# Hybrid decoder trunk on eight cores: the adaLN product in two halves, keys projected ahead of the shift, attention steps of unequal length

## The chip, the cores and the metric

The kernel runs on the 8 cores of one Trainium2 chip, one batch row per core; the cores do the same work on different data and don't talk to each other. The metric is device time in microseconds (us) of the slowest core. The kernel before takes 3247.32 us (median of 3 runs, 3246.97 to 3247.74).

## The reference, cut to what matters

One layer with two parallel mixers on the same input h, for D = S = 2048. Per core:

```
mod = silu(c) @ w_ada + b_ada ; shift, scale, gate = split(mod, 3)
h = rmsnorm(x) * gain * (1 + scale) + shift            # [2048 tokens, 2048]
a_u, a_v, a_z, q, k, v, z, g_a, g_b = split(h @ w_in)  # nine blocks of 2048 columns
y_a = gelu(a_u) * (causal 128x128 mixing of layernorm(gelu(a_v))) * silu(a_z)
for each of 8 heads: two causal softmax maps p0, p1 with ALiBi; o = (p0 - lam * p1) @ v
y_b = rmsnorm(o) * silu(z)
m = sigmoid(g_a) * (y_a @ w_a) + sigmoid(g_b) * (y_b @ w_b)
out = rmsnorm(x + gate * (m @ w_out))
```

The scores of a row go through a softmax. A vector added to all keys of a head adds the same number to every score of a row, and the softmax drops it.

## The kernel before, in words

Everything is one program of five hand-written instruction streams (TensorE, VectorE, ScalarE, GpSimd, and SyncE, which issues most DMAs), which wait for each other by semaphores. h is kept transposed in on-chip memory (`hT`: four blocks of 512 tokens, `tb`, each of 16 pieces of 128 channels, `k`). A **group** is one product of 16 matmuls, [128 x 128] by [128 x 512], summed over k in one PSUM bank: 128 output channels by 512 tokens (Q, K, gates), or 128 tokens by 256 channels of V beside 256 of z ("VZ"). Weights come through two buffers (`ring`, "slabs" of 512 columns, cast to bf16 by GpSimd's DMA queue), in the order of the list `jobs`.

In order of time:

- **Start.** SyncE loads w_ada's first 4096 columns (shift and scale) in 16 pieces of 128 rows (2 MB each, four buffers), with tiles of x between them. VectorE casts one half of each piece (line 1096) and ScalarE the other (928); TensorE multiplies each with silu(c), 32 one-column matmuls (666). x is squared on ScalarE (921) and scaled on VectorE (1089), its row factor comes from GpSimd (551). Only when all 16 pieces are summed is the modulation made, and x's tiles are turned by TensorE (`quad`, 680), multiplied and shifted on the way to hT (1127, 938). 16 groups (K and Q of head 0) go with that.
- **Attention**, 8 heads of 16 steps. Step s (head h, row block t = 0 to 15 of 128 tokens) has on TensorE the scores of both maps over t + 1 key blocks (735), two groups of projections (703, 707) cut into its eight slots, and the product with V of step s - 2 (`weigh`, 747, slot 3). VectorE adds ALiBi (1153), finds the row extreme (1157), combines the two maps of step s - 1 (1169) and normalizes the output of step s - 2 (1190); ScalarE takes the exponents (987), copies groups out of PSUM (950 to 965) and squares outputs (995); GpSimd makes the silu gain of z (560 to 566), 1/rms (581 to 586) and issues the next slab in 16 small parts. SyncE turns the combined map by a DMA transpose (435). A head's groups: 16 VZ in steps 0 to 7, then K and Q of the next head. In the last head 16 groups of gate g_a take that place, and 16 more follow it.
- **V** (line 785, a_v with its layernorm), **A** (823 and 832, a_u, a_z and the mixing), **G** (857: the other 96 gate groups, with 8 products for the adaLN gate, 844, spread between), **M** (876, 884: both branch products and the merge), **O** (896: output product, residual, last norm). At the border of two stages TensorE waits until all banks of the stage before are read.

The order of all this is written out in loops over `groups`, `jobs` and the step s. A step takes the same two groups whatever its length:

```
    def step_groups(s):
        return list(range(16 + 2 * s, 18 + 2 * s)) if s < NR else []
```

## Time and profile before

| what | value |
|---|---|
| runs | 3246.97, 3247.32, 3247.74 us |
| the profiled execution's own time | 3246.8 us |
| its span on the slowest core (first to last instruction) | 3245.3 us |
| spans of the eight cores | 3232.0 to 3245.3 us, granted clock 0.991 to 0.993 |
| TensorE busy | 2985.0 us, 92% |
| VectorE, ScalarE, GpSimd busy | 1334.9, 998.7, 838.0 us |

The page is of the slowest core. In the 40 slices of its second part TensorE's digit is 0, 1, 7 in the first three and 9 nearly everywhere after; VectorE has its 6 to 9 in the slices of attention. The chain of waits spends 73% on TensorE, 8% on DMA, 6% on GpSimd, 5% on VectorE. Busy times of TensorE are modelled: matmuls are pipelined, so the mean of a single one (379 ns) is longer than the pace at which they follow each other.

### The profile page before, as it was taken

The numbers are of one execution on the slowest core, as the hardware profiler recorded it, in microseconds if no ns is written. First come the engines' busy times: TensorE is split into PE (matmuls) and PEld (weight loads), VectorE is DVE, ScalarE is ACT, GpSimd is POOL, SyncE is SP. The second block draws the span as 40 slices with busy tenths as digits, with TensorE's granted clock in tenths as the row PEclk, the third lists the DMA queues.
The fourth block names the chain that finished last, engine by engine and source line by source line (L and its number), as shares of the span: only waits on it lengthen the run. The fifth ranks groups of instructions, "written<-read, shape, count | busy, mean of one in ns | idle before, by whom it ended". The sixth has DMA issues, their size and how long they took to land.

```text
span 3245.3 us, 43801 instructions; the slowest of 8 cores (3232.0 to 3245.3 us)
## 1 busy us (share of the span) xinstructions
PE 2985.0 (92%) x15180; PEld 1430.0 (44%) x15180; DVE 1334.9 (41%) x1759; ACT 998.7 (31%) x1879; POOL 838.0 (26%) x1235
## 2 busy tenths in 40 slices
PE   0179999999999999989999999998999999999998
PEld 0144444444444444444444444443444444444443
DVE  1234969687786869691003222221000021212233
ACT  2353444444454444441225333331111100000011
POOL 0006272736455463610000000000000022222343
PEclk9989999999999999999999999999999999999999
DMA  9953544445444544345224242427663935356862
GB/s 284 290 119 45 75 64 78 71 71 79 71 77 67 79 67 78 68 86 114 30 35 47 43 72 46 65 53 175 116 116 80 202 83 104 80 105 120 208 218 116
DMA packets 433878, 324.33 MB, mean 100 GB/s; under 512 B 190464, under 2 KB 411008, under 8 KB 425088
## 3 DMA queue, kind: packets, MB, share of 16 engines
q0 software_dynamic: 185136, 109.10, 27.2%
q1 hardware_dynamic: 248528, 212.44, 23.1%
q8 instruction: 127, 2.08, 0.3%
q14 instruction: 87, 0.71, 0.1%
HBM read 329.89 MB, written 56.62 MB: 119 GB/s over the span
## 4 chain that ended last, share of the span: by engine, by line
PE 73%; DMA 8%; POOL 6%; issue 5%; DVE 5%; SPq 1%; ACT 1%; POOLq 0%; DVEq 0%; ACTq 0%
PE psall L823 14%; PE psall L707 12%; PE psall L857 9%; PE psall L896 7%; PE psall L785 7%; PE psall L876 7%; PE psall L884 7%; PE psall L703 4%; DMA wch<-w_ada 3%; PE psall L747 3%; PE psall L735 3%; DVE Sb L1153 2%; DMA wT<-Sb 2%; DMA xt<-x 1%; POOL tz L562 1%
## 5 line engine op out<-in xcount | busy, mean ns | idle before, releaser
L707 PE MATMUL psall<-hT,ring 128*128 128x512 bf16 x2560 | 640.7, 381 | 18.0 <-DVE hT L1127 11.7
L703 PE MATMUL psall<-ring,hT 128*128 128x512 bf16 x2048 | 485.0, 383 | 0.1
L823 PE MATMUL psall<-hT,ring 128*128 128x512 bf16 x2048 | 447.3, 379 | 1.1 <-ACT XY L1031 1.1
L707 PEld LDWEIGHTS psall<-hT,ring 128*128 128x128 bf16 x2560 | 246.7, 98 | 288.4 <-issue 24.0
L1153 DVE SCALAR_TENSOR_TENSOR Sb<-dist,psall 128x1024 f32<-128x1024 f32 (+7 forms) x384 | 336.8, 904 | 84.8 <-PE psall L735 48.6
L987 ACT ACTIVATE Sb<-Sb,nm 128x128 bf16<-128x128 f32 (+15 forms) x256 | 308.6, 1205 | 170.5 <-DVE nm L1157 169.6
L857 PE MATMUL psall<-hT,ring 128*128 128x512 bf16 x1536 | 337.4, 382 | 10.4 <-DVE scbB L1266 5.5
L1157 DVE TENSOR_REDUCE nm<-Sb 128x1 f32<-128x128 f32 (+15 forms) x256 | 329.3, 1286 | 27.1 <-DVE Sb L1153 0.9
L823 PEld LDWEIGHTS psall<-hT,ring 128*128 128x128 bf16 x2048 | 199.0, 98 | 235.7 <-issue 1.6
L703 PEld LDWEIGHTS psall<-ring,hT 128*128 128x128 bf16 x2048 | 200.3, 99 | 224.7 <-issue 7.6
L735 PE MATMUL psall<-kT,qT 128*128 128x512 bf16 (+3 forms) x640 | 222.5, 348 | 39.0 <-DVE Sb L1153 38.9
L857 PEld LDWEIGHTS psall<-hT,ring 128*128 128x128 bf16 x1536 | 151.1, 98 | 193.4 <-issue 16.8
L876 PE MATMUL psall<-ya,ring 128*128 128x512 bf16 x1024 | 231.5, 379 | 1.2 <-ACT gst L1071 1.2
L884 PE MATMUL psall<-yb,ring 128*128 128x512 bf16 x1024 | 231.5, 379 | 0.0
L1078 ACT ACTIVATE junk<-xo 128x2048 bf16<-128x2048 f32 x16 | 30.6, 1911 | 637.3 <-POOL xo L642 637.3
L785 PE MATMUL psall<-ring,hT 128*128 128x512 bf16 x1024 | 221.5, 379 | 1.2 <-ACT gft L958 1.2
L1169 DVE SCALAR_TENSOR_TENSOR Sb<-Sb,rr,Sb 128x128 bf16<-128x128 bf16 (+15 forms) x128 | 184.9, 1445 | 15.1 <-DVE rr L1166 0.7
L1254 DVE SCALAR_TENSOR_TENSOR svb<-psall,lng_s,C2T 128x512 f32<-128x512 f32 x64 | 47.9, 748 | 315.8 <-PE psall L832 315.8
L581 POOL TENSOR_SCALAR var<-ssq 128x1 f32<-128x1 f32 x128 | 26.9, 210 | 535.6 <-ACT sqj L995 532.1
L747 PE MATMUL psall<-V,wT 128*128 128x256 bf16 x1088 | 141.3, 275 | 26.0 <-DMA wT<-Sb 19.5
L1281 DVE TENSOR_TENSOR t<-psall,sg 128x512 f32<-128x512 f32 x64 | 44.3, 692 | 272.1 <-PE psall L876 160.4
L785 PEld LDWEIGHTS psall<-ring,hT 128*128 128x128 bf16 x1024 | 100.1, 98 | 122.4 <-issue 2.2
(113 smaller groups left out, 2873.7 us busy)
## 6 DMA issues: line engine op xcount, KB each, us to landing
wch<-w_ada SPq DMA_DIRECT2D x16, 2048.0 KB, 31.9
ring<-w_in POOLq DMA_DIRECT2D x224, 128.0 KB, 3.8
ring<-w_in POOLq DMA_DIRECT2D x20, 1024.0 KB, 19.8
ring<-w_in POOLq DMA_DIRECT2D x10, 2048.0 KB, 17.8
xt<-x SPq DMA_DIRECT2D x16, 1024.0 KB, 21.4
sg<-sgT SPq DMA_DIRECT2D x64, 256.0 KB, 4.3
xo<-x SPq DMA_DIRECT2D x16, 1024.0 KB, 6.7
y<-xo SPq DMA_DIRECT2D x16, 1024.0 KB, 6.6
```

The costliest lines, as they stand in the source:

```text
L703: ins = pe.matmul(p_, lhsT=hT[:, tb, k, r * 128:(r + 1) * 128], rhs=sl[:, k, :], start=(k == 0), stop=(k == DC - 1))
L707: ins = pe.matmul(p_, lhsT=sl[:, k, off:off + 128], rhs=hT[:, gr[3], k, :], start=(k == 0), stop=(k == DC - 1))
L735: ins = pe.matmul(ps[2 + 2 * (p % 2) + b % 2][:, 0:n], lhsT=qT[:, c, tt * 128:(tt + 1) * 128], rhs=kT[h % 2][:, c, 512 * b:512 * b + n], s ...
L747: ins = pe.matmul(ps[6 + R % 2][:, 0:256], lhsT=wT[R % 2][:, j * 128:(j + 1) * 128], rhs=V[h % 2][:, j, :], start=(j == 0), stop=(j == tt))
L785: ins = pe.matmul(ps[gq % 6], lhsT=hT[:, tt // 4, k, (tt % 4) * 128:(tt % 4 + 1) * 128], rhs=slab[n % 2][:, k, :], start=(k == 0), stop=(k ...
L823: ins = pe.matmul(p_, lhsT=slab[n % 2][:, k, off:off + 128], rhs=hT[:, 2 * hf + q % 2, k, :], start=(k == 0), stop=(k == DC - 1))
L857: ins = pe.matmul(ps[gq % 7], lhsT=slab[n % 2][:, k, jj * 128:(jj + 1) * 128], rhs=hT[:, tb, k, :], start=(k == 0), stop=(k == DC - 1))
L876: ins = pe.matmul(ps[2 * (u % 4)], lhsT=slab[n % 2][:, k, jj * 128:(jj + 1) * 128], rhs=ya_s[tb][:, k, :], start=(k == 0), stop=(k == DC - 1))
L884: ins = pe.matmul(ps[2 * (u % 4) + 1], lhsT=slab[n % 2][:, k, 256 + jj * 128:256 + (jj + 1) * 128], rhs=yb_s[tb][:, k, :], start=(k == 0), ...
L987: act.activation(out=Eb[i][c][:, 0:n], in_=Sb[i][c][:, 0:n], func=AF.Exp, scale=-1.0, bias=nm[:, i, c:c + 1], accum_out=lsum[:, i, c:c + 1 ...
L1153: dve.scalar_tensor_tensor(out=Sb[i][c][:, 1024 * b:1024 * b + n], in0=dist[:, x0:x0 + n], scalar=slopes[h], in1=two[:, 0:n], op0=ALU.mult ...
L1157: dve.tensor_reduce(out=nm[:, i, c:c + 1], in_=Sb[i][c][:, 0:(tt + 1) * 128], axis=AX.X, op=ALU.min).then_inc(s_min, 1)
```

## The change

- **w_ada in 32 pieces** of 512 rows by 512 columns (1 MB, runs of 2 KB), the 16 of the scale half first. Each is cast whole, even ones on VectorE, odd ones on ScalarE, and summed by 16 one-column matmuls (`ada`). After each four pieces a quarter of the scale is done, and four channel pieces of token block 0 are turned, multiplied and used at once. SyncE's order is: x tiles 0 to 3, the scale half, x tiles 4 to 15, the shift half. x has four buffers, the scaled x two of four tiles each; GpSimd issues the first key slab in four parts before anything else.
- **Keys of heads 0 to 3** (32 groups) are projected from h without the shift (the softmax drops the difference). Those of heads 2 and 3 are stored to memory (`kS`) by DMAs that ScalarE issues, and loaded back at the start of heads 1 and 2. Meanwhile the shift half comes in, one `ada` after each group from the 19th on; then VectorE adds the shift to hT in place, 64 operations (`shift_h`). After it Q of head 0 and eight gate groups follow. So 48 groups come ahead of attention (16 before), and four slabs hold Q beside gate columns ("QG") where they held Q beside K.
- **Attention**: steps have 1, 2 or 3 groups (`PER_STEP`, 32 per head as before); `weigh` and all that follows it moves from step s - 2, slot 3, to step s - 3, slot 0; the combined map is written beside the second map rather than over the first one; the gate's affine step goes from VectorE to GpSimd (`post`), and its store to ScalarE's queue.
- **Stages**: G has 64 groups instead of 96, with an adaLN gate product after every 7 groups instead of every 8 from the 16th on; y_a's loads come between the gate stores; at the borders V, A, G, M, O TensorE waits for one bank at a time.

The diff, cut to its core:

```diff
-    for tb in range(NB):
-        groups += [("K", 0, 0, tb), ("K", 0, 1, tb), ("Q", 0, 0, tb), ("Q", 0, 1, tb)]
...
+    UNITS = [(0, 0), (0, 1), (1, 0), (1, 1), (0, 2), (0, 3), (1, 2), (1, 3)]
+    NPRE = 48
+    PBANK = (0, 1, 5, 6)
+    PER_STEP = (1, 1, 1, 1, 2, 2, 2, 2, 2, 2, 2, 2, 3, 3, 3, 3)
+    HK = 4
+
+    groups = [("K", 2 * a + q // 2, q % 2, tb) for a, tb in UNITS for q in range(4)]
     for tb in range(NB):
+        groups += [("Q", 0, 0, tb), ("Q", 0, 1, tb), ("G", 0, 0, tb), ("G", 1, 0, tb)]
+    for h in range(H):
+        groups += [("VZ", h, 0, tt) for tt in range(NT)]
+        if h + 1 < HK:
+            groups += [("G", 2 * (h + 1) + c, 0, tb) for tb in range(NB) for c in range(2)]
+        elif h + 1 < H:
+            groups += [("K", h + 1, c, tb) for tb in range(NB) for c in range(2)]
+        if h + 1 < H:
+            groups += [("Q", h + 1, c, tb) for tb in range(NB) for c in range(2)]
+    groups += [("G", n_, 0, tb) for n_ in range(8, 16) for tb in range(NB)]
...
+                def load_ada(P):
+                    if 16 <= P < 20:
+                        sp.wait_ge(s_xs, P - 3)
+                    elif P >= 4:
+                        sp.wait_ge(s_cd if P % 2 == 0 else s_ca, (P - 4) // 2 + 1)
+                    sp.dma_start(out=wpiece(P)[:], in_=wada(P)).then_inc(s_wp[P % 4], 16)
...
+                load_slab(pool, 2)
+                load_slab(pool, 3)
                 pool.wait_ge(s_lam, 5)
-                for s in range(NR + 2):
+                for n in range(32, NPRE):
+                    post(n)
+                for s in range(NR + 4):
                     if s >= 1:
-                        for n in step_groups(s - 1)[1:]:
...
+                        for n in step_groups(s - 1)[-1:]:
+                            post(n)
+                    R = s - 3
+                    if 0 <= R < NR:
...
+                for j in range(4):
+                    for P in range(4 * j, 4 * j + 3):
+                        ada(P)
+                    for k in range(4 * j, 4 * j + 3):
+                        quad(k)
+                    ada(4 * j + 3)
+                    quad(4 * j + 3)
+                    pe.wait_ge(s_k01[j], 16)
+                    for k in range(4 * j, 4 * j + 4):
+                        h_ready(k)
+                        for n in range(4):
+                            k_tile(n, k)
...
+                    if n >= 18 and nP < 32:
+                        ada(nP)
+                        nP += 1
...
+                        if slot == 0 and 0 <= s - 3 < NR:
+                            weigh(s - 3)
...
+                        if gq % 7 == 0 and gq // 7 <= NA:
...
-                if c == 0 and R >= 2:
+                if c == 1 and R >= 2:
                     dve.wait_ge(s_wt[i], 16 * (R // 2))
...
+                def shift_h(tb, k):
+                    dve.tensor_scalar(out=hT[:, tb, k, :], in0=hT[:, tb, k, :], scalar1=modT[:, k:k + 1],
+                                      scalar2=None, op0=ALU.add).then_inc(s_fix, 1)
```

**How it moves instructions.** Three places, TensorE each time. First the start, before: all one-column products (`wbf`), then turned pieces of x (`ident_b,xs_all`), then groups (`hT,ring`).

```order
L666 MATMUL psall<-scb,wbf_67 128x1 x32
L680 MATMUL psall<-ident_b,xs_all 128x128 x64
L707 MATMUL psall<-hT,ring_44 128x512 x4
L680 MATMUL psall<-ident_b,xs_all 128x128 x4
L707 MATMUL psall<-hT,ring_44 128x512 x4
```

The same place of the change, its first quarter of the scale, and further on the piece where the shift half's products stand between groups:

```order
L739 MATMUL psall<-scb,wbf_76 128x1 x16
L739 MATMUL psall<-scb,wbf_75 128x1 x16
L751 MATMUL psall<-ident_b,xs_65 128x128 x12
L739 MATMUL psall<-scb,wbf_76 128x1 x16
L751 MATMUL psall<-ident_b,xs_65 128x128 x4
L765 MATMUL psall<-hT,ring_44 128x512 x16
...
L739 MATMUL psall<-scb,wbf_76 128x1 x16
L790 MATMUL psall<-hT,ring_44 128x512 x16
L739 MATMUL psall<-scb,wbf_75 128x1 x16
L790 MATMUL psall<-hT,ring_44 128x512 x16
```

Groups that stood behind the whole of w_ada now start after four of its 32 pieces, and the second half's products are spread over later groups.

Second, the border of two heads in attention, before (scores `kT,qT`, groups `hT,ring` and `ring,hT`, the product with V `V,wT`; the last rows are step 15, then steps 0 and 1 of the next head):

```order
L747 MATMUL psall<-V_78,wT_86 128x256 x14
...
L735 MATMUL psall<-kT_89,qT 128x128
L703 MATMUL psall<-ring_45,hT 128x512 x12
L747 MATMUL psall<-V_78,wT_85 128x256 x15
L703 MATMUL psall<-ring_45,hT 128x512 x4
L735 MATMUL psall<-kT_89,qT 128x128
L703 MATMUL psall<-ring_45,hT 128x512 x16
```

And of the change:

```order
L790 MATMUL psall<-hT,ring_44 128x512 x6
L853 MATMUL psall<-kT_100,qT 128x128
L787 MATMUL psall<-ring_45,hT 128x512 x2
L865 MATMUL psall<-V_89,wT_97 128x256 x14
L787 MATMUL psall<-ring_45,hT 128x512 x6
L853 MATMUL psall<-kT_100,qT 128x128
L787 MATMUL psall<-ring_45,hT 128x512 x8
```

Step 0 now has 16 matmuls of projection instead of 32, and takes V's product of three steps before (14 blocks, row block 13), early in the step; at the end of a head six matmuls stand between two scores instead of four.

Third, the start of stage G, before (gate groups `hT,ring`, adaLN gate `adab,scbB`), then in the change:

```order
L857 MATMUL psall<-hT,ring_44 128x512 x256
L844 MATMUL psall<-adab,scbB 128x256 x16
L857 MATMUL psall<-hT,ring_45 128x512 x128
```

```order
L969 MATMUL psall<-hT,ring_44 128x512 x112
L955 MATMUL psall<-adab,scbB 128x256 x16
L969 MATMUL psall<-hT,ring_44 128x512 x112
```

The first adaLN gate product moved from behind 16 groups to behind 7.

## Rows read from the trace of the kernel before

**Rows 1.** The page: its head

```profile
span 3245.3 us, 43801 instructions; the slowest of 8 cores (3232.0 to 3245.3 us)
```

**Rows 2.** Stretches: us, busy (count) PE, PEld, DVE, ACT, POOL, clock, DMA share, GB/s

```profile
0.00:169.00 169.00, 22.73 (x576) 21.41 (x576) 36.06 (x50) 55.56 (x44) 10.90 (x17) 1.00 0.96 285
...
259.00:404.00 145.00, 137.65 (x699) 67.37 (x697) 110.51 (x137) 68.62 (x155) 71.84 (x122) 1.00 0.47 65
404.00:1454.00 1050.00, 997.25 (x5096) 494.34 (x5096) 822.17 (x1021) 496.66 (x1120) 511.26 (x878) 0.99 0.46 74
1454.00:1525.60 71.60, 61.74 (x287) 28.90 (x287) 16.21 (x28) 12.89 (x23) 5.69 (x11) 0.95 0.48 104
...
2207.00:2568.70 361.70, 350.14 (x1666) 163.66 (x1665) 8.48 (x15) 58.27 (x98) 17.93 (x16) 0.99 0.67 138
```

**Rows 3.** Waits of TensorE: engine, tile, line, what it waited for: us, times, longest

```profile
PE psall L666 <- ACT wbf L928: 141.6, 16, 22.5
PE psall L735 <- DVE Sb L1153: 38.9, 33, 2.1
PE psall L747 <- DMA wT<-Sb: 19.5, 16, 5.8
...
PE psall L857 <- DVE scbB L1266: 5.5, 1, 5.5
...
PE psall L857 <- ACT gst L1071: 5.0, 1, 5.0
```

**Rows 4.** Chain that ended last, in time: start, us, what

```profile
463.85 5.82 DMA wT<-Sb
...
1559.51 189.95 PE psall L785 x880
```

**Rows 5.** Stretches in the start, columns as in rows 2

```profile
60.00:80.00 20.00, 1.99 (x64) 1.88 (x64) 4.22 (x5) 6.39 (x6) 0.55 (x1) 1.00 1.02 319
...
190.00:200.00 10.00, 2.35 (x9) 0.95 (x10) 3.79 (x6) 5.71 (x7) 1.10 (x2) 0.56 0.33 123
```

**Rows 6.** The same view, around the start of the last gate products

```profile
2208.00:2270.00 62.00, 53.30 (x240) 23.72 (x240) 4.09 (x6) 6.06 (x9) 1.67 (x2) 0.97 1.00 229
```

**Rows 7.** DMA issues by line: count, KB each, median us to landing

```profile
wch<-w_ada SPq DMA_DIRECT2D x16, 2048.0 KB, 31.9
...
ring<-w_in POOLq DMA_DIRECT2D x10, 2048.0 KB, 17.8
```

**Rows 8.** Groups of instructions of ScalarE in the start: busy us, mean ns

```profile
L928 ACT ACTIVATE wbf<-wch 128x2048 bf16<-128x2048 f32 x16 | 30.6, 1910 | 80.1 <-DMA wch<-w_ada 80.1
L921 ACT ACTIVATE xs_all<-xt 128x2048 bf16<-128x2048 f32 x16 | 30.5, 1909 | 30.9 <-DMA xt<-x 30.9
...
L963 ACT ACTIVATE kT<-psall 128x512 bf16<-128x512 f32 x8 | 4.7, 589 | 6.4 <-PE psall L707 6.4
```

**Rows 9.** The same of VectorE, in the start

```profile
L1089 DVE TENSOR_SCALAR xs_all<-xt,rstd 128x2048 bf16<-128x2048 f32 x16 | 20.6, 1286 | 13.2 <-POOL rstd L551 13.2
```

**Rows 10.** The same of VectorE, after the start

```profile
L1153 DVE SCALAR_TENSOR_TENSOR Sb<-dist,psall 128x1024 f32<-128x1024 f32 x160 | 193.1, 1215 | 18.2 <-DMA wT<-Sb 12.8 <-PE psall L735 4.8 <-issue 0.2
...
L1157 DVE TENSOR_REDUCE nm<-Sb 128x1 f32<-128x2048 f32 x16 | 36.6, 2286 | 1.6
...
L1169 DVE SCALAR_TENSOR_TENSOR Sb<-Sb,rr,Sb 128x2048 bf16<-128x2048 bf16 x8 | 18.8, 2351 | 0.9
...
L1244 DVE TENSOR_SCALAR XY<-XY,rs,nb 128x2048 bf16<-128x2048 bf16 x16 | 12.9, 869 | 0.6 <-DVE nb L1240 0.3
```

**Rows 11.** The same of GpSimd, whole span

```profile
L562 POOL TENSOR_TENSOR tz<-tz,zt 128x256 f32<-128x256 f32 x128 | 96.2, 752 | 19.2 <-DVE yn L1190 0.9 <-POOL tz L560 0.4
```

**Rows 12.** Timeline of TensorE at the border between two heads

```profile
1003.53 0.22 PE L735 MATMUL psall<-kT,qT 128*128 128x128 bf16 x1 [1.88 <-DVE Sb L1153]
...
1006.90 1.80 PE L747 MATMUL psall<-V,wT 128*128 128x256 bf16 x15 [0.40 <-DMA wT<-Sb]
...
1017.02 1.91 PE L747 MATMUL psall<-V,wT 128*128 128x256 bf16 x16 [1.25 <-DMA wT<-Sb]
```

More of the change, by code:

```diff
@@ L432, in _ @@
+                for s in range(NR + 3):
                     R = s
@@ L506, in _ @@
                 sp.wait_ge(s_agm, NA)
+                for i in range(8):
+                    sp.wait_ge(s_gsp[i], 64)
                 load_sg(0)
@@ L545, in _ @@
             def _(pool):
[L546 removed]
                 pool.dma_start(out=ident_b[:], in_=c_ident).then_inc(s_idb, 16)
+                for q in range(4):
+                    k = slice(4 * q, 4 * q + 4)
+                    pool.dma_start(out=slab[0][:, k, :], in_=wsrc(w_in, 4 * D, 512)[:, k, :]).then_inc(s_k01[q], 16)
                 pool.wait_ge(s_mh, 1)
@@ new lines, in _ @@
+                for tt in range(4):
+                    square(tt)
+                for j in range(4):
+                    cast(4 * j + 1)
+                    cast(4 * j + 3)
+                    act.wait_ge(s_mod, 2 * (j + 1))
+                    h_odd(4 * j + 1)
+                    h_odd(4 * j + 3)
+                for n in range(4):
+                    evac(n)
+                for tt in range(4, 8):
+                    square(tt)
+                for k in range(1, DC, 2):
+                    h_odd(DC + k)
@@ new lines, in _ @@
+                act.wait_ge(s_lam, 2)
+                act.activation(out=ld[:, 2:4], in_=ld[:, 0:2], func=AF.Exp).then_inc(s_lexp, 1)
+                square(8)
+                square(9)
+                for n in range(4, 8):
+                    evac(n)
+                for q in range(4):
+                    square(10 + q)
+                    evac(8 + q)
+                for q in range(4):
+                    h_odd(2 * DC + 4 * q + 1)
+                    h_odd(2 * DC + 4 * q + 3)
+                    if q < 2:
+                        square(14 + q)
+                    evac(12 + q)
@@ new lines, in _ @@
+                for q in range(4):
+                    h_odd(3 * DC + 4 * q + 1)
+                    h_odd(3 * DC + 4 * q + 3)
+                    evac(16 + q)
+                    if q == 3:
+                        cast(17)
+                nP = 19
+                for n in range(20, 32):
+                    if n % 2 == 1 and nP < 32:
+                        cast(nP)
+                        nP += 2
+                    evac(n)
+                while nP < 32:
+                    cast(nP)
+                    nP += 2
@@ L982, in exponent @@
+                for n in range(32, NPRE):
+                    evac(n)
                 def exponent(R, c):
@@ new lines, in _ @@
+                scale_x(12)
+                scale_x(13)
+                for k in range(0, DC, 2):
+                    h_even(2 * DC + k)
+                    if k in (4, 8):
+                        scale_x(13 + k // 4)
+                for k in range(0, DC, 2):
+                    h_even(3 * DC + k)
+                    if k == 8:
+                        cast(16)
+                for j in range(4):
+                    if j:
+                        cast(16 + 4 * j)
+                    cast(18 + 4 * j)
+                    q = slice(4 * j, 4 * j + 4)
+                    dve.wait_ge(s_ada, 20 + 4 * j)
+                    dve.tensor_tensor(out=modT[:, q], in0=ps[7][:, q], in1=badT[:, q], op=ALU.add).then_inc(s_sh, 1)
+                    dve.wait_ge(s_sh, j + 1)
+                    if j == 0:
+                        dve.wait_ge(s_pg, 16)
+                    for k in range(4 * j, 4 * j + 4):
+                        shift_h(0, k)
@@ L1141, in bias_max @@
+                for k in range(DC):
+                    shift_h(1, k)
+                dve.wait_ge(s_pg, 28)
+                for k in range(DC):
+                    shift_h(2, k)
+                dve.wait_ge(s_pg, 32)
+                for k in range(DC):
+                    shift_h(3, k)
                 def bias_max(R, c):
```

777 lines of the change are left out of this document (410 added, 367 removed).

## The prediction

> **What bounds the kernel now.** I read the page's head, then a table of stretches, the waits of TensorE, and the queues behind the longest waits. The span is 3245.3 us [rows 1]; the execution took 3246.8 by its own time, so 1.5 lie around the span, and it stands 0.5 under the median of 3247.32. I forecast against 3246.8.
>
> In the first 169 us TensorE is busy for 22.73 us while the DMA engines are busy for 0.96 of the time at 285 GB/s [rows 2]. Its longest wait is there: 141.6 us for ScalarE's casts of w_ada [rows 3]. The cast itself is 1910 ns, and ScalarE was waiting for the transfer for 80.1 us [rows 8], so the start is bound by memory: 33.6 MB of w_ada and the x tiles come before the first turned piece. The first score comes at 259 us. The eight heads (259 to 1454) take 1195 us, 149.4 a head, of which TensorE is idle for 145 - 137.65 and 1050 - 997.25, together 60.1 us [rows 2]; 38.9 of it is scores waiting for VectorE's Sb and 19.5 V's product waiting for the turned map wT [rows 3]. A piece of the latter takes 5.82 us in the DMA transpose [rows 4]. The tail of attention takes 71.6, G 361.7 of which 11.6 are idle [rows 2]. Everywhere else TensorE is dense: 880 matmuls in 189.95 us [rows 4], 0.2159 each, so a group of 16 is **3.454 us**. V, A, M and O have their work unchanged but for the borders; they take 3245.3 - 259 - 1195 - 71.6 - 361.7 = 1358.
>
> **The new start.** The order is x tiles 0 to 3 (4.2 MB), the scale half (16.8 MB), with GpSimd's first key slab (4.2 MB) beside them: 25.2 MB. The transfer rate is not in the trace for pieces of 2 KB runs. Bounds: 229 GB/s, the stretch with 1 KB runs and full DMA engines [rows 6], and 319 GB/s, w_ada's 16 KB runs [rows 5]. I take 290, nearer the long runs since 285 is also the mean of the mixed first stretch [rows 2].
> 1. 25.2 / 290 = 87 us, and 2.4 before the first transfer moves: 89. (At 229: 112; at 319: 81.)
> 2. The last piece's chain: cast 1.91 [rows 8], 16 one-column products, scale, turn and copy, some 1.7 as an estimate, and 16 matmuls 3.5, twice that at the low clock if it is low: 99.
> 3. The four open key banks are then copied, 4 x 0.589 [rows 8] = 2.4, beside four squares of the next x tiles at 1909 ns [rows 8] plus ScalarE's turn of them, 8.4, and VectorE's scaling of the last one, 1.286 [rows 9] and 1 for its row factor. TensorE has nothing until the second token block is scaled: 112, an idle gap of 13.
> 4. The next four key groups with 16 turns of x (0.39 each, an estimate): 4 x 3.45 and 16 x 0.39 = 20, 3.4 at the low clock, and 5 for a bank whose copy stands behind the next squares: 140.5. Groups 8 to 11: 13.8. Groups 12 to 19 with 32 turns: 40.1. A wait of 3 for the first piece of the shift half, whose cast stands between other work. Groups 20 to 31 with 12 `ada` of 0.5 (an estimate too): 47.4. End: **245**.
> 5. The last slabs and pieces, 12.6 MB, come after group 23's buffer is free (213): 43.4 at 290. The shift half is then complete at 257; the 64 shifts follow four to a token block's piece. One is a bf16 operation of 512 columns; a bf16 of 2048 columns takes 869 ns [rows 10], so about 0.27 each, 16 in 4.3 us ahead of each block's Q, hidden behind the 13.8 us of the block before but for the first.
> 6. 16 groups of Q and gate: 55.3. First score at 257 + 55 = **312**, which is 53 later than now, for 32 groups that have left the later parts (32 x 3.454 = 110.5). Bounds: 285 (319 GB/s, no gap but 13) to 345 (229 GB/s).
>
> Rows show what a gap costs. In the stretch 190 to 200, TensorE was busy for 2.35 of 10 us, and the granted clock stands at 0.56 [rows 5], near the lower level of 1.2 GHz against 2.4. The Trainium skill, "TensorE: Matmul & The Clock Gate", section "HAM oscillation — how this bites in real kernels", says that bursts of matmuls between DMA waits are throttled anew after each wait, so such a kernel pays for every gap, not only for the first. That row agrees. By that rule each of the start's three gaps (before quarter 1, at 99, at 245) would cost the first 16 matmuls once more, 3.4 each: 319 instead of 312, a sum 7 longer. My sum has one such charge.
>
> **Attention.** A head's 32 groups take 110.5; scores and V's product (2 x 0.108 for each of t + 1 blocks, sixteen steps) take 29.4: 139.9 is the floor per head, so the rest of 149.4 is waiting. Now both sorts of step have two groups, and short steps are limited by TensorE, long ones by VectorE. At t = 15 VectorE has four additions at 1.215, two reductions at 2.286, one combination at 2.351 [rows 10] and some 0.7 of small work: 12.5. TensorE with two groups has 6.9 + 1.7 + 1.5 = 10.1, so it stands there; with three it has 13.6 and covers VectorE. At t = 0 to 3 it has one group: about 5. There GpSimd has the silu gain, three operations at 752 ns [rows 11] plus its 1/rms 1.2 and a slab part 1.55, estimates from the same view: 5.2. In t = 4 to 8 it is 7.6 against TensorE's 7.7 to 8.5. These come close without exceeding it for long.
>
> V's product one step later: in the timeline at the head border the products of rows 14 and 15 wait 0.40 and 1.25 us for wT, and the scores 1.88 for Sb [rows 12]. Short first steps run against this: step 15's combination ends 22 us after that step's start, the transpose takes 5.82 [rows 4], and three steps later TensorE is at 13.6 + 5 + 5.3 = 24, so it waits about 3.1, and 0.4 more for Sb. With 0.7 in t = 10 to 15 that is 4.6 a head, so **144.5 a head, 1156** for eight; bounds 1119 (the floor) and 1195 (nothing saved). The affine step of the gate taken from VectorE saves nothing that the sum needs; the work on GpSimd and the store on ScalarE's queue are inside the 5.2 and 7.6 above, which are the thin places.
>
> **Tail, G and the rest.** The tail is 16 groups and three V products, 55.3 + 4.8: **60.5** (now 71.6, with 9.9 idle). G: 64 x 3.454 + 8 x 1.9 = 236.3, and one wait for the first slab of adaLN gate weights, which follows the fifth gate slab: 17.8 [rows 7] + 9.5 against the 24.2 us of seven groups, 3: **240** (bounds 236 and 245). Now that wait is 5.5 and the copy's 5.0 [rows 3], and 96 groups. The borders by bank hide a ScalarE copy each, 1 us or less: 0 (bounds -4 and +2, the 5.0 of G's being the nearest row). The rest stays at **1358**.
>
> **Sum**: 312 + 1156 + 60.5 + 240 + 1358 = 3126.5, with 1.5 around it 3128; rounded down for the borders: **3127 us**, 3.7% less. Where the gain comes from: the start does 110.5 of group work in 53 more us, +57; heads +39; tail +11; G +11, after its 32 groups.
>
> **Rivals.**
> - The heads stay at 149.4: the wait for Sb in long steps is replaced by one for wT or for GpSimd's gate chain in short steps. For it: 5.2 against 5 at t = 0 to 3, and copies queued on ScalarE in order. Against it: VectorE's wait is the largest now, and 13.6 covers 12.5. Then +39: 3166. Chance 0.17.
> - The pieces of w_ada move at 229 GB/s: first score at 345, 3160. For it: their runs are an eighth of those at 319; against it: they are twice those at 229. Chance 0.13.
> - Better: 319 GB/s, start 285 and heads at 142, so 27 and 20 less, and the tail's and borders' idle gone, 6: 3074. Chance 0.08.
> - Slower than before: a w_ada piece isn't freed until its cast, and the cast waits for the product before it on VectorE or ScalarE, behind squares, copies and scalings. A piece's round trip is then latency bound. Now a 2 MB piece takes 31.9 us from issue to landing with four in flight [rows 7]; if a quarter (four pieces of 1 MB) took as long as that 31.9 instead of 4.2 MB / 290 = 14.5, eight quarters would cost 8 x 17.4 = 139 more: 3266. It decides from a quarter above 29.5 us, where the gain of 120 is gone. Against it: 319 GB/s was reached with four buffers freed just so [rows 5]. Chance 0.04.
> - The change does nothing: the 32 groups moved ahead don't fill DMA time, since TensorE starts them only when the transfers end (first score at 259 + 110 = 369), which is 57 over 312; and heads (39), tail and G (22) give nothing either: 3127 + 57 + 39 + 22 = 3245. For it: TensorE's work is the same in sum. Against it: 90 to 245 us then has turned pieces and matmuls where it had none. Chance 0.02.
>
> **How the numbers follow.** The forecast has 0.56, and its own bounds are 3100 to 3150. The range takes in the better case and both worse ones, 3068 to 3172; what lies outside are the last two rivals and sums of two. A measurement of this kernel can tell about 0.2%, 6.5 us, from no change. Faster by more has 0.94, within 0.02, slower 0.04.
>
> **What would show it.** The first score at 312 (285 to 345), with a TensorE gap near 100 us and the DMA share near 1 until 87. Heads of 144.5, the largest idle time ahead of V's product in the third step, and none over 1 us ahead of scores in t = 12 to 15. A tail of 60 and G of 240. Wrong would be: DMA well below 290 GB/s in 10 to 87 us, first key group after 112, heads at 149 with TensorE waiting for GpSimd's gain or a gate copy, or V, A, M and O away from 1358 by more than 5.

## The result and the profile after

The changed kernel takes 3190.94 us in the median of ten runs; three of them fell in a slower state of the chip, which the kernel before shows too, so the ratios here are of fast runs alone, 3186.52 us in the median against 3246.97. Against the kernel before the ratio is **0.982**, 95% interval 0.981 to 0.983. It is faster, but by 1.8% where 3.7% were forecast: 3127 was given, with 3068 to 3172 as the range, and the time lies above it.

The profiled execution took 3186.9 us, its span on the slowest core is 3185.4. Stretches of that span, columns as in [rows 2], cut at the first score, the end of the eight heads, the first product of V, and the two ends of G:

```profile
0.00:325.20 325.20, 212.22 (x1511) 109.15 (x1536) 76.73 (x164) 113.12 (x132) 23.86 (x38) 0.90 0.75 195
325.20:1489.60 1164.40, 1124.47 (x5668) 559.76 (x5783) 937.80 (x1144) 562.60 (x1272) 656.40 (x1039) 1.00 0.50 80
1489.60:1569.70 80.10, 59.60 (x294) 29.00 (x297) 9.26 (x11) 13.72 (x25) 17.73 (x28) 0.90 0.47 97
...
2251.90:2509.50 257.60, 238.54 (x1132) 114.57 (x1153) 7.39 (x14) 39.41 (x65) 14.87 (x13) 0.96 0.81 161
```

Read against the terms of the forecast's sum (the last column is measured minus forecast):

| term | forecast | measured | difference |
|---|---|---|---|
| start, to the first score | 312 | 325.2 | +13.2 |
| eight heads | 1156 | 1164.4 | +8.4 |
| tail, to V's first product | 60.5 | 80.1 | +19.6 |
| G | 240 | 257.6 | +17.6 |
| V, A, M and O | 1358 | 225.7 + 456.5 + 442.1 + 233.8 = 1358.1 | +0.1 |
| sum, with 1.5 around the span | 3128 | 3186.9 | +58.9 |

The four differences are all of the miss. TensorE's waits, columns as in [rows 3], say where to look:

```profile
PE psall L739 <- DVE wbf L1261: 47.0, 7, 31.7
PE psall L739 <- ACT wbf L1040: 29.2, 9, 6.5
PE psall L897 <- DMA ring<-w_in: 20.7, 1, 20.7
PE psall L955 <- DMA adab<-w_ada: 17.8, 2, 12.2
PE psall L865 <- DMA wT<-Sb: 17.5, 8, 3.4
PE psall L853 <- DVE Sb L1356: 13.6, 26, 1.2
PE psall L751 <- DVE xs L1254: 13.0, 1, 13.0
PE psall L790 <- DVE hT L1280: 9.6, 1, 9.6
```

The two rows of L739 are the start's products waiting for w_ada, with the wait for the first casts among them, 76.2 where [rows 3] had 141.6. VectorE's Sb (L853) has gone from 38.9 to 13.6, wT (L865) from 19.5 to 17.5. The 13.0 of L751 is the idle gap of 13 that the forecast had at 99 us. **Three more rows are new**: V's first product waits 20.7 for its slab (L897), the adaLN gate products of G wait for theirs (L955), and a product of the start is put down to VectorE's hT (L790). All three turn out to be weight slabs.

**The tail.** The chain of waits of the changed kernel between the last gate group and V (start, us, what):

```profile
1549.58 0.61 ACT gft L1084
...
1550.39 0.49 POOL gst L629
...
1550.95 18.58 DMA ring<-w_in
```

ScalarE copies the last gate group, GpSimd makes its affine step, and only then is V's first slab issued, which takes 18.58 us. In the kernel before, GpSimd's timeline has that issue some 44 us ahead of the end of the tail (V began at 1525.6):

```profile
1481.35 1.24 POOL L355 DMA_DIRECT2D ring<-w_in  x1 [0.30 <-issue]
```

In the changed kernel GpSimd's queue had the affine steps of the tail's sixteen gate groups in front; that the buffer was free long before, experiment 1 shows.

**G.** The first line of TensorE's weight loads is seven groups, the second the first adaLN gate product; the third and fourth are the last such pair (start, us, in brackets the idle time before):

```profile
2251.89 23.89 PEld L969 LDWEIGHTS psall<-hT,ring 128*128 128x128 bf16 x112
2281.88 3.12 PEld L955 LDWEIGHTS psall<-adab,scbB 128*128 128x128 bf16 x16 [6.09 <-issue]
...
2441.92 23.95 PEld L969 LDWEIGHTS psall<-hT,ring 128*128 128x128 bf16 x112
2478.55 3.12 PEld L955 LDWEIGHTS psall<-adab,scbB 128*128 128x128 bf16 x16 [12.68 <-issue]
```

TensorE stands 6.09 us ahead of the first product and 12.68 ahead of the last. GpSimd's timeline shows what the slabs stood behind:

```profile
2252.45 1.14 POOL L391 DMA_DIRECT2D ring<-w_in  x1 [56.14 <-PE psall L945]
2256.75 1.14 POOL L673 DMA_DIRECT2D adab<-w_ada  x1 [3.15 <-DVE yst L1451]
...
2437.53 1.14 POOL L403 DMA_DIRECT2D ring<-w_a  x1 [19.57 <-PE psall L969]
2438.66 1.15 POOL L404 DMA_DIRECT2D ring<-w_b  x1
2442.91 1.15 POOL L673 DMA_DIRECT2D adab<-w_ada  x1 [3.09 <-PE psall L955]
```

Each of the two (`adab`) is issued behind another slab (2 MB in bf16, read as 4.2 MB of fp32): the second of the gate slabs at 2252.45, and the first slab of M, two halves at 2437.53 and 2438.66. (The waits view has 17.8 us for both, from the modelled ends of the matmuls; the weight loads have 18.8.)

**The start.** The first group of Q began at 267.71. The tile view of the slab buffers gives the two issues of its slab and the time to landing:

```profile
L403 POOL DMA_DIRECT2D ring<-w_in x1: 1179/1179/1179, 209.6 to 209.6; - x1
L404 POOL DMA_DIRECT2D ring<-w_in x1: 1150/1150/1150, 210.8 to 210.8; - x1
...
DMA to landing us min/median/max: 33.8/45.0/56.3
```

The second half, issued at 210.8, landed 56.3 us later, at 267.1. The page names VectorE's hT for this wait. VectorE's timeline speaks against it:

```profile
258.25 0.16 DVE L1329 TENSOR_TENSOR modT<-psall,badT 128x4 f32<-128x4 f32 x1 [7.72 <-PE psall L739]
258.52 13.74 DVE L1280 TENSOR_SCALAR hT<-hT,modT 128x512 bf16<-128x512 bf16 x52
```

The first group of Q needs 16 shifts, 12 of which were done before; the other four ended near 259.6, eight us before TensorE went on. A wait for several semaphores is put down to the one named last in the profile; what was late here is the slab. On each of the eight cores the group begins 0.2 to 0.6 us after its slab has landed.

### The profile page after: what moved, and what is told of

The parts are those of the page before. It is cut to its first block, busy times and chain, and to the rows that moved or that the text cites. A ratio compares the mean times of both kernels' runs of the same rounds, so it can differ in the third digit from the quotient of the medians.

```text
span 3185.4 us, 44041 instructions; the slowest of 8 cores (3157.2 to 3185.4 us)
## 1 busy us (share of the span) xinstructions
PE 2973.5 (93%) x14885; PEld 1430.0 (45%) x15180; DVE 1348.0 (42%) x1801; ACT 995.1 (31%) x1879; POOL 929.1 (29%) x1302
## 3 DMA queue, kind: packets, MB, share of 16 engines
q0 software_dynamic: 185184, 109.10, 27.6%
## 4 chain that ended last, share of the span: by engine, by line
PE 84%; DMA 7%; DVE 3%; issue 3%; POOL 2%; ACT 1%; SPq 1%; POOLq 0%; DVEq 0%; ACTq 0%
PE psall L790 18%; PE psall L993 14%; PE psall L936 14%; PE psall L787 10%; PE psall L897 7%; PE psall L1006 7%; PE psall L969 5%; PE psall L853 4%; PE psall L865 3%; DMA wps<-w_ada 2%; DMA adab<-w_ada 2%; DVE Sb L1356 1%; DMA wpt<-w_ada 1%; DMA wT<-Sb 1%; PE psall L765 1%
## 5 line engine op out<-in xcount | busy, mean ns | idle before, releaser
L790 PE MATMUL psall<-hT,ring 128*128 128x512 bf16 x2878 | 696.3, 382 | 19.4 <-DVE hT L1280 9.6
L936 PE MATMUL psall<-hT,ring 128*128 128x512 bf16 x2002 | 444.0, 379 | 2.4
L790 PEld LDWEIGHTS psall<-hT,ring 128*128 128x128 bf16 x2944 | 284.1, 98 | 343.3 <-issue 27.1
L936 PEld LDWEIGHTS psall<-hT,ring 128*128 128x128 bf16 x2048 | 199.1, 98 | 234.3
L897 PE MATMUL psall<-ring,hT 128*128 128x512 bf16 x1003 | 222.3, 381 | 21.7 <-DMA ring<-w_in 20.7
L853 PE MATMUL psall<-kT,qT 128*128 128x512 bf16 (+3 forms) x620 | 214.4, 346 | 17.9 <-DVE Sb L1356 13.6
L969 PE MATMUL psall<-hT,ring 128*128 128x512 bf16 x1001 | 222.2, 381 | 1.2
L897 PEld LDWEIGHTS psall<-ring,hT 128*128 128x128 bf16 x1024 | 100.6, 98 | 143.2 <-issue 24.4
L865 PE MATMUL psall<-V,wT 128*128 128x256 bf16 x1088 | 140.9, 274 | 17.6 <-DMA wT<-Sb 17.5
L969 PEld LDWEIGHTS psall<-hT,ring 128*128 128x128 bf16 x1024 | 100.7, 98 | 120.1 <-issue 1.9
L993 PEld LDWEIGHTS psall<-ya,ring 128*128 128x128 bf16 x1024 | 100.2, 98 | 120.8
L993 PEld LDWEIGHTS psall<-yb,ring 128*128 128x128 bf16 x1024 | 100.2, 98 | 120.8
```

Source lines behind the costliest of these rows:

```text
L790: ins = pe.matmul(bank(n), lhsT=sl[:, k, off:off + 128], rhs=hT[:, gr[3], k, :], start=(k == 0), stop=(k == DC - 1))
L853: ins = pe.matmul(ps[2 + 2 * (p % 2) + b % 2][:, 0:n], lhsT=qT[:, c, tt * 128:(tt + 1) * 128], rhs=kT[h % 2][:, c, 512 * b:512 * b + n], s ...
L865: ins = pe.matmul(ps[6 + R % 2][:, 0:256], lhsT=wT[R % 2][:, j * 128:(j + 1) * 128], rhs=V[h % 2][:, j, :], start=(j == 0), stop=(j == tt))
L897: ins = pe.matmul(ps[gq % 6], lhsT=hT[:, tt // 4, k, (tt % 4) * 128:(tt % 4 + 1) * 128], rhs=slab[n % 2][:, k, :], start=(k == 0), stop=(k ...
L936: ins = pe.matmul(p_, lhsT=slab[n % 2][:, k, off:off + 128], rhs=hT[:, 2 * hf + q % 2, k, :], start=(k == 0), stop=(k == DC - 1))
L969: ins = pe.matmul(ps[gq % 7], lhsT=slab[n % 2][:, k, jj * 128:(jj + 1) * 128], rhs=hT[:, tb, k, :], start=(k == 0), stop=(k == DC - 1))
```

## The experiments

Lengths of one step of a head, from the start of its first score to the next step's, mean of the six middle heads of the slowest core (worked out from the weight loads of the scores' line in each trace), in us. They are used below:

```
step                     0      1      2      3    8      9     12     13     14     15   attention
before                 9.57   9.92   7.34   7.56  8.65   8.97  10.22  10.89  11.54  12.21  1193.0
changed                5.10   5.63   8.49   3.99  9.03   9.71  12.73  13.17  13.64  14.13  1162.0
e6  equal steps        9.83   8.76   8.98   7.45 10.21   8.82  11.18  11.71  12.56  13.66  1226.4
e8  group to step 2    5.13   5.60  11.56   3.99  8.66  11.64  11.15  13.03  13.64  14.14  1183.5
e9  V later in step 2  5.08   5.65   6.99   3.99  9.97   9.83  12.73  13.17  13.64  14.14  1161.3
e11 equal, slot 3      9.65   8.76   8.98   7.45 10.78   8.63  10.21  10.87  11.54  12.21  1192.4
e12 slot 3            10.72   5.31   5.52   3.99  9.67   9.98  12.69  14.36  13.55  13.51  1189.5
```

"Attention" is the first score to the last.

**1. V's first slab ahead of the gates' affine steps.**

```diff
+                    if s == NR:
+                        load_slab(pool, jnum[("V", 0)])
                     for n in step_groups(s)[:-1]:
                         post(n)
                 post(NGR - 1)
 
-                for i in range(ND):
+                for i in range(1, ND):
                     load_slab(pool, jnum[("V", i)])
```

> V's first slab is issued at the first step of attention's tail on GpSimd, ahead of the affine steps of the tail's sixteen gate groups. Theory (GpSimd's queue held the load until the last gate was copied, issue at 1550 us, landing 18.6 us later): the slab is issued near 1494 us and lands by 1520, the idle time of 20.6 us ahead of V's first product goes to under 2, and the time falls by 19 to 21 us against the changed kernel (ratio to the kernel before near 0.976). Rival (the buffer or the DMA engines were not free earlier): issue or landing stays near 1550 to 1570, gain under 5 us (0.981).

Ratio 0.977 (0.975 to 0.978). The slab is issued at 1496.65 in GpSimd's timeline:

```profile
1496.65 1.24 POOL L389 DMA_DIRECT2D ring<-w_in  x1 [0.31 <-issue]
```

The first product of V follows the last gate group with no wait for a slab left. Against the changed kernel's 0.982 that is 0.0055 of 3247, 18 us: the theory, just under the 19 to 21 that it gave and far over the rival's 5.

**2. adaLN gate slabs ahead of the slabs that they stood behind.**

```diff
-                for n in range(jnum[("A", 1)], jnum[("G", 6)]):
+                for n in range(jnum[("A", 1)], jnum[("G", 5)]):
                     load_slab(pool, n)
...
                 load_ada(0)
+                load_slab(pool, jnum[("G", 5)])
                 load_ada(1)
...
-                load_slab(pool, jnum[("M", 0)])
                 load_ada(7)
+                load_slab(pool, jnum[("M", 0)])
```

> In stage G the first adaLN gate slab is issued ahead of the second gate slab, and the last one ahead of the first slab of stage M. Theory (each waits behind a 2 MB slab in the same queue): the idle times of 6.0 and 12.6 us ahead of the adaLN products go, G is 238 to 242 us instead of 257.6, the time falls by 16 to 18 us (ratio to the kernel before near 0.977). Rival (the slabs of adaLN move slowly beside the loads of y_a and the gate stores, whatever stands before them): idle falls by less than half, G over 248, gain under 9 us.

Ratio 0.977 (0.976 to 0.979), 15 us less: the theory, just under its 16 to 18. G is 237.8 us from its first to M's first weight load (2254.0 to 2491.8). TensorE's weight loads at the first product now show 0.76 us of idle time where 6.09 were:

```profile
2278.63 1.66 PEld L956 LDWEIGHTS psall<-adab,scbB 128*128 128x128 bf16 x16 [0.76 <-issue]
```

The last product, which stood for 12.68, now follows its seven groups with no wait; the second has one of 2.83, as its slab is loaded into the same buffer only after the first.

**3. The shift half two groups earlier.**

```diff
-                    if n >= 18 and nP < 32:
+                    if n >= 16 and nP < 32:
...
-                    if k == 8:
-                        cast(16)
+                    if k in (0, 8):
+                        cast(16 + k // 4)
...
-                    if q == 3:
-                        cast(17)
-                nP = 19
+                    if q in (0, 2):
+                        cast(17 + q)
+                nP = 21
```

> The products of the shift half start after the 17th key group instead of the 19th, with their casts moved ahead to match. Theory (the first Q group waits for its slab, 4.2 MB in runs of 1 KB that share the DMA engines with the shift half from 210 us on; what the shift half moves earlier, the slab need not share): the slab lands 7 to 10 us earlier, first score at 315 to 319 instead of 325.2, gain 6 to 10 us (ratio near 0.979 to 0.980). Rival A (the slab is slow for its own runs): lands at 266 as before, the shift is done earlier, gain under 2 us. Rival B (the casts, now among the turned pieces of x, hold up the copies of the third and fourth token block): groups 12 to 19 take longer than their 41 us, no gain.

Ratio 0.978 (0.976 to 0.980), 13 us less; the mean of the eight cores' first scores goes from 321.4 to 307.1. The slab's second half lands at 246.6 on the slowest core, where it landed at 267.1, so rival A (it lands as before) is out. The direction is the theory's, the size twice that in the first score: two groups are some 8 us, but the DMA engines also moved more in the time before the slab was issued. Two stretches of this run, and the same two of the changed kernel, columns as in [rows 2]:

```profile
160.00:180.00 20.00, 18.69 (x164) 10.78 (x162) 6.70 (x12) 10.37 (x17) 0.55 (x1) 1.00 0.73 227
180.00:200.00 20.00, 19.34 (x179) 10.62 (x178) 5.91 (x11) 9.13 (x12) 0.00 (x0) 1.00 0.74 237
```

```profile
160.00:180.00 20.00, 18.58 (x136) 10.49 (x137) 6.90 (x12) 10.13 (x16) 0.79 (x2) 1.00 0.45 144
180.00:200.00 20.00, 16.60 (x136) 8.89 (x137) 4.30 (x6) 8.97 (x11) 0.00 (x0) 0.91 0.45 148
```

227 and 237 GB/s stand against 144 and 148: 3.4 MB more in 40 us, which the slab need not share any more. At the 236 GB/s of the changed kernel's 240 to 260 us (its row stands in the part on the clock) that is some 14 us, an estimate.

**4. The three together:** the edits of 1, 2 and 3 in one kernel.

> The three edits together. Theory: the gains add, 41 to 49 us less than the changed kernel, 3142 to 3150 us at the clock of that run, ratio to the kernel before 0.967 to 0.970. Rival (what is saved is idle time that a later wait takes up, or the clock): less than 30 us, ratio over 0.973.

Ratio **0.967** (0.966 to 0.969), 3135.25 us: 48 us less than the changed kernel by the ratios, as the theory had it, and faster than both. The stretches of its profile, in the order of the forecast's terms (start, heads, tail, G):

```profile
0.00:313.10 313.10, 220.92 (x1536) 110.66 (x1537) 78.81 (x164) 112.70 (x132) 23.81 (x38) 0.90 0.77 203
313.10:1478.60 1165.50, 1133.59 (x5782) 561.35 (x5783) 937.28 (x1144) 562.01 (x1271) 655.20 (x1039) 0.99 0.50 80
1478.60:1539.80 61.20, 59.58 (x300) 28.97 (x298) 9.52 (x11) 13.12 (x24) 15.98 (x26) 1.00 0.56 120
...
2219.90:2454.70 234.80, 234.80 (x1156) 112.66 (x1154) 7.39 (x14) 39.33 (x65) 14.84 (x13) 1.00 0.89 177
```

These are 313.1, 1165.5, 61.2 and 234.8, against 312, 1156, 60.5 and 240 of the forecast. With the slabs in time, all terms but the heads are within 6 us (G lies 5.2 under its forecast).

**5. The changed kernel again,** beside the next three.

> The changed kernel itself, on the chip of the three runs beside it: ratio to the kernel before 0.981 to 0.984, first score at 316 to 326 us over its cores, heads of 145 to 146 us.

Ratio 0.982 (0.981 to 0.984). The mean first score of the cores is 321.1, attention 1160.8.

**6. Equal steps.**

```diff
-    PER_STEP = (1, 1, 1, 1, 2, 2, 2, 2, 2, 2, 2, 2, 3, 3, 3, 3)
+    PER_STEP = (2,) * 16
...
-        PART_STEP = {1: [0], 2: [1], 3: [2], 4: [3], 5: [4], 6: [5], 7: [6], 8: [7],
-                     10: [0], 11: [1], 12: [2, 3], 13: [4], 14: [5, 6], 15: [7]}
+        PART_STEP = {1: [0], 2: [1, 2], 3: [3], 4: [4, 5], 5: [6], 6: [7],
+                     9: [0], 10: [1, 2], 11: [3], 12: [4], 13: [5], 14: [6, 7]}
```

> Two groups in each step of attention, as before the change, with the slab parts in the steps in which they stood before; all else as changed. Theory (the 31 us that attention lost against the kernel before come from the third group in steps 12 to 15, which covers VectorE): steps 12 to 15 take 10.3 to 12.0 us with waits for Sb again, heads 148 to 149.4, and 20 to 30 us more than the changed kernel (ratio 0.988 to 0.992). Rival (they come from V's product one step later and the combined map written beside the second one): heads stay under 146.5, at most 8 us more (ratio under 0.985).

Ratio 1.003 (1.002 to 1.005): 68 us more than the changed kernel, so slower even than the kernel before. Both expectations are off; the theory has the sign. This edit also moves the slab parts, so the 68 us aren't the step lengths' alone. Steps 12 to 15 don't go back to the 10.2 to 12.2 of the kernel before, they take about a us more. What VectorE waits for between 480 and 1480 us, here and then in the changed kernel, points at the scores:

```profile
DVE Sb L1356 <- PE psall L853: 137.8, 107, 2.9
```

```profile
DVE Sb L1356 <- PE psall L853: 82.6, 79, 2.0
```

**7. The same slab in runs of 2 KB.**

```diff
+                if kind == "QG" and n == 2:
+                    w_ = wsrc(w_in, 3 * D, 512)
+                    for u in range(2):
+                        pool.dma_start(out=slab[s][:, 8 * u:8 * u + 8, :], in_=w_[:, 8 * u:8 * u + 8, :]).then_inc(s_ring[s], 16)
+                    return
```

> The first slab of Q and gate columns is read as 512 neighbouring columns of Q, runs of 2 KB instead of 1 KB, the same 4.2 MB; the gate groups of head 0 then use other columns, so the output of those is not the gate. Theory (what moved the forecast's 290 GB/s to 233 is the 1 KB runs of this slab): the slab lands 6 us or more earlier, at 260 or before, and the first score comes 5 to 9 us earlier. Rival (the bytes that share the engines from 210 us on decide, whatever their runs): it lands within 3 us of the changed kernel's and the first score moves by less than 3 us.

Ratio 0.981 (0.979 to 0.983), too near the changed kernel's 0.982 to tell them apart by it. The first score comes at 316.2 in the mean of the cores instead of 321.1, and on the slowest core the slab lands at most 36.4 us after issue instead of 56.3 (over the eight cores 35.7 to 37.1; in the changed kernel 49.8 to 56.7):

```profile
L398 POOL DMA_DIRECT2D ring<-w_in x2: 883/898/912, 208.2 to 209.1; - x2
...
DMA to landing us min/median/max: 22.4/29.4/36.4
```

So the runs are worth 13 to 21 us of the landing, at the same 4.2 MB beside the same shift half. They are not all of it: in experiment 3 the same 1 KB runs, with less of the shift half left beside them, landed 39.6 to 43.3 us after issue. Only 5 us reach the first score, since the shift half itself is complete near 257 and its last shifts are next in line: TensorE now waits 1.7 to 2.1 us ahead of the first group of Q on every core, where the changed kernel has 1.8 to 9.6. This is the theory, at the low end of what it gave. The Trainium skill, "DMA: Bandwidth & Descriptors", section "Queues, rings and completion order", says that each DMA engine takes turns between the queues that have work, a whole packet of several descriptors at a time. If a packet holds as many runs of either length, the queue with the shorter ones gets fewer bytes per turn; the measured 56.3 and 36.4 would agree with that in kind, but no run here shows what a packet held.

**8. One group from step 12 to step 2.**

```diff
-    PER_STEP = (1, 1, 1, 1, 2, 2, 2, 2, 2, 2, 2, 2, 3, 3, 3, 3)
+    PER_STEP = (1, 1, 2, 1, 2, 2, 2, 2, 2, 2, 2, 2, 2, 3, 3, 3)
```

> One group moves from step 12 to step 2 of each head. Theory (step 2 of a head stands for some 2 us since wT of row 15 is late, 7.8 us where its work is 5.8; a second group covers it): step 2 takes 9.0 to 9.6, step 12 falls from 12.75 to 10.2 to 10.8 and waits for Sb by 0.5 to 1.2; a head is 0.5 to 1.5 us shorter, 4 to 11 us in all (ratio 0.001 to 0.003 under the changed kernel's). Rival (step 2 waits for wT as much as before, since wT depends on work that the group delays too, or step 12 loses as much as step 2 gains): within 2 us, or longer.

Ratio 0.989 (0.987 to 0.991), some 21 us more: the rival, and worse. Step 2 grows by 3.07, nearly the whole group (3.45). The wait stands at the head of the step: V's product of row 15 comes in slot 0, before the added group, as the changed kernel's timeline of TensorE shows for a step 2 that begins at 473.5 (in brackets the idle time, 2.02):

```profile
476.09 1.91 PE L865 MATMUL psall<-V,wT 128*128 128x256 bf16 x16 [2.02 <-DMA wT<-Sb]
```

A group covers only what comes behind it. Step 12 falls by 1.58 instead of 3.45, since VectorE is the later one there without the third group, and step 9 (+1.93) now needs the next slab early. The waits of TensorE in attention (20.6 instead of 13.6 for Sb, and 13.8 for the slab; for wT it is 12.6 instead of 17.5):

```profile
PE psall L853 <- DVE Sb L1356: 20.6, 26, 1.9
PE psall L790 <- DMA ring<-w_in: 13.8, 7, 2.8
```

**9, 10. V's product later in step 2, on top of the three edits, and the three edits again.**

```diff
-                        if slot == 0 and 0 <= s - 3 < NR:
+                        if slot == (5 if s % NT == 2 and s < NR else 0) and 0 <= s - 3 < NR:
```

> On top of the three edits, V's product of row 15, which opens step 2 of the next head, moves behind five eighths of that step. Theory (step 2 stood for 1.3 to 2 us for wT with nothing ahead of it to cover, and a group helps only ahead of the wait): step 2 falls from 7.5 to 9.1 to 5.9 to 6.6, a head by 1 to 2.5 us, 7 to 17 us in all against the three edits alone (ratio lower by 0.002 to 0.005). Rival (ScalarE's square of that product now stands ahead of the copy of the step's group, so the wait moves to steps 3 and 4): steps 2 to 4 together fall by less than 0.5, under 4 us in all.

> The three edits again, on the chip of the run beside it: ratio to the kernel before 0.966 to 0.969, heads of 145 to 146 us, step 2 of a head 7.5 to 9.1 us.

Ratios 0.968 (0.966 to 0.970) and 0.967 (0.965 to 0.969): no difference. The repeat agrees with experiment 4. Step 2 does fall, from 9.16 in the repeat to 6.99, but steps 4 and 8 grow from 7.67 to 8.09 and from 9.02 to 9.97 (worked out as in the table). The waits of TensorE, first with the product later, then of the repeat:

```profile
PE psall L856 <- DVE Sb L1359: 28.3, 40, 2.5
```

```profile
PE psall L868 <- DMA wT<-Sb: 18.5, 7, 5.0
PE psall L856 <- DVE Sb L1359: 13.7, 26, 1.2
```

For wT 2.3 us are left, and the wait for Sb is 28.3 instead of 13.7: 10.3 of it stand in step 2 itself and 5.6 in steps 8 and 9, where the repeat has none and 1.1. The wait moved, as the rival said, though to other steps than it named: steps 2 to 4 together are 1.75 shorter, not under 0.5.

**11, 12. V's product in slot 3,** where the kernel before has it, once with equal steps and once with the changed ones.

```diff
-                        if slot == 0 and 0 <= s - 3 < NR:
+                        if slot == 3 and 0 <= s - 3 < NR:
```

> Two groups in each step, as in the run on equal steps, and V's product of step s - 3 in slot 3, where the kernel before has it, instead of slot 0. Theory (in slot 0 its 1.5 to 1.9 us stand between the two score blocks of one 1024-wide addition, and VectorE, which is late in long steps, waits for that: 137.8 us there): steps 12 to 15 fall from 11.2, 11.7, 12.6, 13.7 to 10.3 to 12.3, heads from 153.3 to 149 to 150, some 25 to 35 us less (ratio 0.993 to 0.996). Rival (the place in the step does not matter; the combined map beside the second one or the gate chain costs it): within 8 us of it, ratio over 1.000.

> The changed kernel with V's product in slot 3 and nothing else changed. Theory (with three groups TensorE is the later one in steps 12 to 15, so the place costs nothing there; in step 2 half a step more stands ahead of the wait for wT): heads 144 to 146, within 8 us of the changed kernel, ratio 0.979 to 0.983. Rival (what waits behind V's product, ScalarE's square and the copies, is later and holds TensorE in the short steps): heads over 147, ratio over 0.985.

With equal steps: ratio 0.992 (0.989 to 0.994), 37 us less than in slot 0. Steps 12 to 15 are 10.21, 10.87, 11.54 and 12.21, within 0.02 us those of the kernel before, and attention takes 1192.4 where it took 1193.0. VectorE's wait for the scores between 480 and 1480 us falls from experiment 6's 137.8 to 68.3. So the product's place in the step made experiment 6 slow, and with equal steps the lag of three steps, the combined map's new place and the gate's step on GpSimd together bring attention nothing.

With the changed steps: ratio 0.994 (0.992 to 0.996), 38 us more than the changed kernel. My theory (within 8) fell, the rival's size held, but most of the wait has another name. In its waits of TensorE slabs lead:

```profile
PE psall L787 <- DMA ring<-w_in: 27.6, 7, 4.6
```

That is as much as attention grows by, 27.5; the waits for ScalarE's gate copies, which the rival meant, are 11.9, against the 17.5 for wT that are gone. The tail grows by some 10. Step 0 grows by 5.6 us. GpSimd, which forms 1/rms after V's product, issues the slab in parts in the same order. At the six borders of the middle heads the last part is issued 1.1 us ahead of step 0 and lands 4.0 to 4.5 after its start, and TensorE goes on within 0.2 us of that; in the changed kernel it is issued 5.7 to 6.0 ahead and lands 2.1 to 2.8 before. So later parts hold the short first step. An order of parts that fits slot 3 was not tried.

## Why the prediction was wrong

By its own steps:

- **Start, steps 1 to 4 and the shift half of step 5: held.** The last piece of the scale half landed at 88.3 (forecast 89), the first key groups ended at 98 (99), the gap ended at 111.4 (112), group 31 at 245.0 (245), and the shift half was complete by 258 (257). The DMA engines moved 289 GB/s from 10 to 87 us, where 290 was taken.
- **Start, the slab of steps 5 and 6: failed.** I put the slab and the pieces into one stream of 12.6 MB at 290 GB/s. The pieces ended when the sum said, the slab didn't: its runs are 1 KB, and beside 2 KB runs it took 56.3 us. It was [rows 6] (229 GB/s) that had runs like these, and I used it as a bound for w_ada only, not for the slab. That is some 8 of the 13.2 on the slowest core (9.57 of wait, of which 1.7 are there without the slab), and 0.1 to 8 over the eight cores; experiments 3 and 7 show it. The rest is 1.1 of the shift half, the 1.7 for its last shifts, and 2.2 between the first group of Q and the first score (57.5 for 55.3).
- **Heads: mechanism held, size off by 8.4.** 145.5 a head, 144.5 forecast. VectorE is covered in the longest steps: no score of steps 13 to 15 waits for Sb, and step 15 takes 14.13 where 13.6 was forecast. The largest wait is wT in step 2, 8.49 less some 5.5 of work (experiment 12's step 2 has the same work, no wait for wT, and takes 5.52): 3.0 a head where 3.1 was given. What I missed are waits of 0.4 to 1 us in each of steps 8 to 11: of the 13.6 us that scores still wait for Sb, 10.0 stand ahead of scores of steps 9 to 12, where the sum had 0.7 a head for steps 10 to 15. Two slips in the working are small: 22 + 5.82 - 24 is 3.8 and not 3.1, and 3.1 + 0.4 + 0.7 is 4.2 and not 4.6; both put right give 4.9, 2.4 more in eight heads. On what won the 31 us: unequal steps with slot 0 take 1162.0, with slot 3 1189.5, equal ones with slot 3 1192.4 and with slot 0 1226.4. I had credited the steps alone; with slot 3 they win little, but there TensorE waits 27.6 for late slab parts, so what they would win without that stays open.
- **Tail: failed, +19.6.** The forecast wrote that the gate's affine step on GpSimd lay inside that engine's time, and it compared busy times (5.2 against 5). It didn't go through GpSimd's queue to its end: behind the last affine step stands the load of V's first slab, which in the kernel before waited for no gate. The sum of 60.5 had no term for a wait there, and it took 20.7. Experiment 1.
- **G: failed, +17.6.** The first adaLN slab was put down at 3 and cost 6.1. The wait for the last, 12.7, was put at nothing: its load is issued behind M's first slab, which the kernel before issues 57 us after the last adaLN slab. Experiment 2.
- **The rest: held** at 1358.1, and with it the zero for the borders by bank. That edit was not undone by itself. The agreement to 0.1 is luck in part, as V is 0.8 longer than before and M 1.2 shorter.

None of the rivals happened: heads didn't stay at 149.4, the pieces of w_ada weren't slow, no quarter took 32 us. Most of the miss has one kind, loads that stand behind other work in GpSimd's queue or beside other transfers, in three places: 19.6 and 17.6, and some 8 of the start's 13.2. These 45 of the 58.9 are what takes the time out of the range; the 8.4 of the heads are of another kind. Experiment 4 moves just these loads, and its ratio of 0.967 stands 13 us above the forecast's 0.963.

On the clock: the trace agrees in kind with the rule of the Trainium skill ("TensorE: Matmul & The Clock Gate", section "HAM oscillation — how this bites in real kernels") that each gap is paid anew. The stretches around the third gap have the granted clock at 0.67 and 0.74:

```profile
240.00:260.00 20.00, 6.63 (x63) 3.30 (x62) 2.87 (x8) 4.31 (x3) 2.28 (x2) 0.67 1.13 236
260.00:280.00 20.00, 12.23 (x50) 5.51 (x53) 12.26 (x47) 1.71 (x3) 0.00 (x0) 0.74 0.74 87
```

The price is smaller than the 3.4 us that the forecast took for one gap: 49 matmuls behind it took 12.11 us in the chain, the next 49 took 10.74. Behind the gap of 13.0 that ended at 111.4 us, four matmuls took 1.86 where later fours took 0.86; behind the wait of 20.7 for V's slab, 36 took 10.02:

```profile
112.81 1.86 PE psall L765 x4
...
119.30 0.86 PE psall L765 x4
...
267.71 12.11 PE psall L790 x49
279.87 10.74 PE psall L790 x49
...
1570.16 10.02 PE psall L897 x36
```

That is 1.4 us for the third gap, 2.2 for V's (36 at 0.2159 are 7.8), and some 2.9 for the one that ended at 111.4, with the turned pieces between its matmuls counted. Behind the third gap seven matmuls followed each other at 0.43 us, the pace of the 1.2 GHz level, and behind V's ten, before it was 0.216 again.

## What to carry to other kernels

When an operation moves to another engine, follow that engine's queue to the next DMA issue behind it, beyond the stage at hand: here a 0.62 us operation cost 20 us because a weight load was next in the queue, and its engine's busy time said nothing of it. Price every slab by its own run length and by what shares the engines when it moves, not by the mean rate of the stretch. When two edits meet in one loop, as the number of groups and the place of V's product did, what one alone gives says little about the pair: with unequal steps, the product in slot 3 pushed back the slab parts behind it in GpSimd's queue, and TensorE waited 27.6 us for them.

## What the hardware showed that was not expected

The same 4.2 MB landed 35.7 to 37.1 us after issue in 2 KB runs and 49.8 to 56.7 us in 1 KB runs, with the same transfers beside it. And a gap of 9.6 us in the start cost 1.4 us of slower matmuls, less than half of the 3.4 that the forecast took for sixteen at the low level.
